# The first network's down projection by Strassen's algorithm in a hybrid encoder step on eight cores

## The chip, the cores and the metric

One Trainium2 chip, one kernel launched once on its 8 cores. The metric is the device time of the slowest core in microseconds (us). Each core has five engines with an in-order queue each: PE (TensorE, matmuls), DVE (VectorE), ACT (ScalarE), POOL (GpSimd) and SP, which here only issues DMAs. They meet through semaphores. Seven cores own 74 of the 512 prompt rows each (with a halo of 16 rows, a window of 90), the eighth owns the 64 sample rows.

## The reference

The model is a two-layer encoder trunk. Layer 0 mixes by a gated recurrence beside selected sparse attention, layer 1 by causal pooling, and each layer stands between two half-step SwiGLU networks:

```
def swiglu(u, wg, wu, wd):
    return (jax.nn.silu(u @ wg) * (u @ wu)) @ wd
...
hp = hp + 0.5 * swiglu(rms_norm(hp, norm_ffn1[l]), ffn1_wg[l], ffn1_wu[l], ffn1_wd[l])
```

D_MODEL is 1024, D_FF 2816, all in float32. This case concerns the product with `wd` of the first network of layer 0 (2816 x 1024), which every core computes for all 528 rows (512 and 16 meta rows, or the sample's), as the mixer behind it reads them all.

## The kernel before

Activations lie feature by row: `resid` is 8 chunks of 128 features by 528 rows (`SLOTS`), the hidden layer 22 chunks. A product of float32 precision is made of three matmul passes: each operand is split into a high part (ACT copies it to the matmul type) and a low part (the operand less its high part). The passes are high by high, weight high by feature low, and weight low by feature high. For weights the unit is a slab: SP loads it into a slot `raw`, ACT writes `w_high` (`high_part`, L576), DVE writes `w_low` (`low_part`, L450), both two slabs ahead of PE, each into one of two buffers, and PE runs the two high passes and then the low one (`unit`).

The first network runs in three stages. Six hidden chunks are computed plainly, then 16 in eight pairs by Strassen's algorithm with seven products each (`block_product`, L1672). Then comes the down projection: 16 slabs of 128 x 1408 (`U_DN1`, 8 output chunks by 2 halves of the hidden chunks), 66 matmuls of 264 columns each (`columns`, L1583). After every second slab DVE adds the bank to `resid` (L1166), ACT writes `x_high` (L584) and a square (L591), DVE writes `x_low` (L977) and POOL adds the square to a running sum (L1507). The hidden chunks' own high and low parts come in the stages before: ACT L638, DVE L1059. Behind the down projection, PE goes on with the mixer's input projection (slab `U_AF`).

Order is written out by hand: each engine's program is one list, and a wait stands where it was written. In the down projection, turn `n` of ACT's list is the high part of slab n+2 and on every second turn the two copies; turn `n` of DVE's is the wait for slab n, the addition, the low part of slab n+2 and `x_low`. SP loads slabs into three slots, each when the low part of the slab before it in that slot is done. POOL's list holds the eight accumulating DMAs of the pairs (L1499), then the square sums.

Of the kernel before, what the change touches and what calls it, by code (L numbers as in the profile page):

```python
# [15 lines left out]
F32 = mybir.dt.float32  # L16
# [6 lines left out]
P = 128  # L23
# [45 lines left out]
DN1_W = FC // 2 * P  # L69

# [9 lines left out]
U_AF = U_DN1 + 2 * DC  # L80
# [23 lines left out]
LB_TURN = 4  # L104
# [45 lines left out]

def raw_slot(n):
# [44 lines left out]
def build(nc, d):  # L196

    with ExitStack() as ctx:
# [35 lines left out]
        with ExitStack() as first:  # L234
# [5 lines left out]
            hid_high = sb("hid_high", [P, FC, SLOTS], F32R, first)  # L240
            hid_low = sb("hid_low", [P, FC, SLOTS], F32R, first)
# [14 lines left out]
        with ExitStack() as fourth:  # L256
# [7 lines left out]
            b_x = sb("b_x", [P, 8, DC // 2, HALF], F32R, fourth)  # L264

# [103 lines left out]

        ps = ctx.enter_context(nc.psum_tensor("ps", [P, 8, 512], F32))  # L370
# [1785 lines left out]
```

## Time and profile before

| | us |
|---|---|
| three runs | 849.6, 852.89, 928.81 (median 852.89) |
| the profiled execution | 847.9, its span 846.1 |
| spans of its eight cores | 837.7 to 846.1 |
| busy in the span: PE, DVE, ACT, POOL | 809.1, 619.7, 486.8, 61.8 |

The profile is of the slowest core, number 6. Busy times are shares of the whole span and say little of a single stage: stage bounds are read from the times at which a line's instructions start and end. A matmul's recorded duration covers its passage through the array; the next one starts earlier, so the pace of PE is the distance between starts.

### The profile page before, as it was taken

How to read it: one execution, taken by the hardware profiler on the slowest of the kernel's cores; microseconds unless marked ns; L12 is line 12 of the kernel's file. 1: busy time of each engine (PE TensorE's matmuls, PEld its weight loads, DVE VectorE, ACT ScalarE, POOL GpSimd, SP SyncE). 2: the span in 40 equal slices, each digit the busy share in tenths (PEclk: the TensorE clock that was granted, in tenths of full speed). 3: DMA queues.
4: the chain of work that ended last, by engine and by line, in shares of the span. 5: the costliest groups of instructions: out<-in, count | busy, mean ns of one | idle time of the engine just before them, and what ended most of it. 6: DMA issues, size and time to landing. Idle time of an engine off the chain costs nothing.

```text
span 846.1 us, 12685 instructions; the slowest of 8 cores (837.7 to 846.1 us)
## 1 busy us (share of the span) xinstructions
PE 809.1 (96%) x5194; PEld 687.3 (81%) x5194; DVE 619.7 (73%) x711; ACT 486.8 (58%) x546; POOL 61.8 (7%) x46
## 2 busy tenths in 40 slices
PE   7999999999999999999999888899999999899995
PEld 7999999999999999999878766666666666566663
DVE  4787988889893334325688966888878888679884
ACT  5534444444453322224978764877877777487772
POOL 0000000000000001001006521100020000200000
PEclk9999999999999999999999989999999999899998
DMA  8333344444445222216634716999999999999970
GB/s 254 113 139 76 101 127 123 125 125 127 112 149 181 75 98 100 87 52 237 215 108 174 236 50 218 334 342 349 349 325 338 347 344 336 335 347 346 336 274 14
DMA packets 28013, 171.76 MB, mean 203 GB/s; under 512 B 3885, under 2 KB 4781, under 8 KB 10676
## 3 DMA queue, kind: packets, MB, share of 16 engines
q1 hardware_dynamic: 26228, 165.71, 57.0%
q0 software_dynamic: 1152, 4.19, 3.1%
q10 hardware_dynamic: 576, 1.05, 0.5%
q8 instruction: 41, 0.67, 0.3%
q14 instruction: 16, 0.13, 0.1%
HBM read 169.56 MB, written 1.39 MB: 202 GB/s over the span
## 4 chain that ended last, share of the span: by engine, by line
PE 74%; DMA 8%; DVE 7%; issue 4%; ACT 3%; POOL 2%; DVEq 0%; SPq 0%; ACTq 0%; POOLq 0%
PE ps L1583 26%; PE ps L1602 25%; PE ps L1672 10%; PE ps L1893 8%; DMA raw<-in_w_up 7%; DVE w_low L450 3%; ACT w_high L576 2%; DMA resid<-in_x 1%; POOL w_low L450 1%; DVE scratch L1102 1%; DVE w_kept L1032 1%; PE ps L1969 1%; DVE raw L1032 1%; DVE bank_kept L1102 1%; PE ps L1921 1%
## 5 line engine op out<-in xcount | busy, mean ns | idle before, releaser
L576 ACT ACTIVATE w_high<-raw 128x1024 fp32r<-128x1024 f32 (+4 forms) x100 | 145.0, 1458 | 117.0 <-PE ps L1583 56.3
L450 DVE TENSOR_TENSOR w_low<-raw,w_high 128x1024 fp32r<-128x1024 f32 (+4 forms) x95 | 161.8, 1706 | 44.1 <-PE ps L1583 33.7
L450 DVE TENSOR_TENSOR w_low<-raw_more,w_high 128x2048 fp32r<-128x2048 f32 x76 | 173.2, 2283 | 11.1 <-ACT w_high L576 10.9
L576 ACT ACTIVATE w_high<-raw_more 128x2048 fp32r<-128x2048 f32 x78 | 149.6, 1919 | 54.8 <-PE ps L1602 19.3
L1602 PE MATMUL ps<-w_high,tok_high 128*90 128x512 f32 x264 | 106.2, 402 | 0.7 <-DVE tok_low L1438 0.7
L1602 PE MATMUL ps<-w_high,tok_low 128*90 128x512 f32 x264 | 104.4, 395 | 0.0
L1602 PE MATMUL ps<-w_low,tok_high 128*90 128x512 f32 x264 | 72.2, 395 | 2.9 <-DVE w_low L450 2.9
L1583 PE MATMUL ps<-hid_low,w_high 128*128 128x264 f32 x352 | 71.4, 284 | 0.0
L1583 PE MATMUL ps<-hid_high,w_high 128*128 128x264 f32 x352 | 71.3, 284 | 0.0
L1672 PE MATMUL ps<-b_x,w_high 128*128 128x264 f32 x512 | 67.3, 284 | 0.0
L1672 PEld LDWEIGHTS ps<-b_x,w_high 128*128 128x128 f32 x512 | 64.2, 188 | 0.0
L1602 PEld LDWEIGHTS ps<-w_low,tok_high 128*90 128x90 f32 x264 | 41.0, 157 | 23.9 <-DVE w_low L450 4.5
L1602 PEld LDWEIGHTS ps<-w_high,tok_high 128*90 128x90 f32 x264 | 41.4, 157 | 19.7 <-issue 1.0
L1583 PE MATMUL ps<-x_high,w_high 128*128 128x264 f32 x256 | 52.4, 286 | 4.8 <-DVE x_low L977 3.8
L1602 PEld LDWEIGHTS ps<-w_high,tok_low 128*90 128x90 f32 x264 | 41.2, 156 | 17.8
L1583 PEld LDWEIGHTS ps<-hid_low,w_high 128*128 128x128 f32 x352 | 54.6, 188 | 0.0
L1583 PEld LDWEIGHTS ps<-hid_high,w_high 128*128 128x128 f32 x352 | 54.3, 188 | 0.0
L1893 PE MATMUL ps<-w_high,hid_t_high 128*90 128x512 f32 x132 | 52.2, 395 | 0.2
L1583 PE MATMUL ps<-x_low,w_high 128*128 128x264 f32 x256 | 52.0, 284 | 0.0
L1893 PE MATMUL ps<-w_high,hid_t_low 128*90 128x512 f32 x132 | 51.8, 392 | 0.0
L634 ACT ACTIVATE scratch<-scratch 128x528 f32<-128x528 f32 x22 | 14.2, 646 | 58.4 <-DVE scratch L1102 47.2
L1583 PE MATMUL ps<-hid_high,w_low 128*128 128x264 f32 x352 | 45.5, 285 | 0.0
(295 smaller groups left out, 1404.6 us busy)
## 6 DMA issues: line engine op xcount, KB each, us to landing
raw_more<-in_w_up SPq DMA_DIRECT2D x52, 1024.0 KB, 32.4
raw<-in_w_up SPq DMA_DIRECT2D x35, 1024.0 KB, 7.0
raw_more<-in_w_dn SPq DMA_DIRECT2D x26, 1024.0 KB, 26.7
raw<-in_w_dn SPq DMA_DIRECT2D x16, 704.0 KB, 4.0
raw<-in_w_dn SPq DMA_DIRECT2D x7, 1024.0 KB, 27.2
resid<-in_x SPq DMA_DIRECT2D x8, 528.0 KB, 9.6
raw<-in_w_up POOLq DMA_DIRECT2D x8, 512.0 KB, 5.6
raw<-in_w_out SPq DMA_DIRECT2D x4, 1024.0 KB, 5.7
```

The source lines that it names most:

```text
L450: ops.tensor_tensor(share(w_low, n), raw(n), share(w_high, n), ALU.subtract) \
L576: a.activation(share(w_high, n), raw(n), ACT.Copy).then_inc(high_done, 1)
L634: a.activation(work[:, 0], work[:, 0], ACT.Silu).then_inc(s["silu_done"], 1)
L1032: v.tensor_tensor(out, a, b, op).then_inc(s["w_summed"], 1)
L1102: v.tensor_tensor(out, kept, pair(product_bank(i, p)), ALU.add).then_inc(s["post_done"], 1)
L1583: ins = mm(ps[:, bank + half, 0:HALF], w[:, m, k], x[:, k_of + k, half * HALF:(half + 1) * HALF], start=(first and k == 0 and i == 0), sto ...
L1602: ins = mm(ps[0:n, bank, 0:w.shape[2]], x[:, k_of + k], w[:, k], start=(first and k == 0 and i == 0), stop=(last and k == w.shape[1] - 1))
L1672: ins = mm(ps[:, product_bank(i, p) + m, 0:HALF], w[:, m, k], b_parts[p][:, j, k], start=(first and k == 0 and j == 0), stop=(last and k = ...
L1893: ins = mm(ps[0:WIN, bank + b, :], x[:, 2 * i + k], w[:, k, b], start=(first and k == 0 and j == 0), stop=(last and k == 1))
L1921: last = transpose(ps[:, 4 + j % 2, i * WIN:(i + 1) * WIN], hid_tok[0:WIN, j % 2, i * P:(i + 1) * P], ident[0:WIN, 0:WIN])
L1969: last = mm(ps[0:WIN, g // 2, g % 2 * 256:(g % 2 + 1) * 256], pooled_t[:, 2 * g + k], w_pool[:, g, k], start=(k == 0), stop=(k == 1))
```

## The change

The down projection goes from 16 slabs of 66 matmuls to seven products (in the order D2, D1, D5, D6, D3, D7, D4) over four pairs of output chunks: 28 slabs of the same size, 33 matmuls each, with one bank per product and pair. The hidden layer is kept whole in float32 (`hid`) and read as four blocks: even and odd chunks by left and right 264 rows. What each engine does now:

- SP loads four blocks of the weights into a ring of four slots, six times, and six times a block A21 into `x_spare`, 34 loads and accumulations of 128 x 1408 in place of 16 loads.
- POOL adds A22 to four of those by accumulating DMAs, computes four sums of feature blocks (`h_sum`, 264 rows by 11 chunks, in pieces of 6 and 5 chunks) and the low parts of five (`h_low_part`, the same two pieces); in the pair stage it computes the low parts of the first two, 16 pieces of one chunk and 2 of three.
- ACT makes the high parts of the five later feature blocks (1584 and 1320 columns), and copies four banks to `u_down`.
- DVE computes 12 sums of weights (`down_sum`, three products by four pairs), the low parts of 28 slabs, and after each product one or two additions from its bank (`post`).

```diff
+        hid_by = hid.rearrange("p (k r) n -> p r k n", r=2)
+        h11, h12 = hid_by[:, 0, :, 0:HALF], hid_by[:, 0, :, HALF:SLOTS]
+        h21, h22 = hid_by[:, 1, :, 0:HALF], hid_by[:, 1, :, HALF:SLOTS]
+        h_of = {D2: h21, D1: h11, D5: h11, D6: h11, D3: h22, D7: h12, D4: h11}
...
+            for q in range(DOWN_PAIRS):
+                wait_low(sync, down(D1, q))
+                load_ring(q, A11)
+            for q in range(2):
+                load_spare(4 + q, q)
+            for q in range(DOWN_PAIRS):
+                sync.wait_ge(s["down_summed"], down_sums_until(D6, q))
+                load_ring(q, A12)
...
-            for n in range(U_DN1, U_AF):
-                high_part(n + 2)
+            def down_high_part(p, q):
+
+                if p == D5:
+                    act.wait_ge(s["s1_in" if q % 2 == 0 else "s1_odd_in"], 16 * (q // 2 + 1 + (PAIRS if q % 2 == 0 else 0)))
+                elif p in SUMMED:
+                    act.wait_ge(s["down_summed"], down_sums_until(p, q))
+                else:
+                    ring_landed(act, p, q)
+                high_part(down(p, q))
+
+            def h_high_part(p, part):
+
+                act.wait_ge(unit_used, down(p - 1, 0))
+                if p != D3:
+                    act.wait_ge(s["h_summed"], {D5: 2, D6: 4, D7: 6, D4: 8}[p])
+                a.activation(h_parts[:, p % 2, 0, K_PARTS[part]], h_of[p][:, K_PARTS[part]], ACT.Copy) \
+                    .then_inc(s["h_high"], 1)
...
+            for j in range(DOWN_UNITS):
+                if j + 2 < DOWN_UNITS:
+                    down_high_part(*divmod(j + 2, DOWN_PAIRS))
...
+                p, q = divmod(j, DOWN_PAIRS)
+                if q == DOWN_PAIRS - 1 and p + 2 < PRODUCTS:
+                    h_high_part(p + 2, 0)
+                if q == 0 and D2 < p < D4:
+                    h_high_part(p + 1, 1)
+                if p == D1:
+                    act.wait_ge(unit_used, down(p, q) + 1)
+                    a.activation(u_down(q), ps[:, j % 8, 0:HALF], ACT.Copy).then_inc(s["u_down_done"], 1)
...
-            for n in range(U_DN1, U_AF):
-                if (n - U_DN1) % 2:
-                    c = (n - U_DN1) // 2
-                    dve.wait_ge(unit_used, n + 1)
-                    dve.wait_ge(resid_in[c // 2], 32)
-                    v.scalar_tensor_tensor(split(resid[:, c]), pair(2 * (c % 3)), 0.5, split(resid[:, c]),
-                                           ALU.mult, ALU.add).then_inc(s["resid_done"], 1)
-                    if c == DC - 1:
-                        x_low_part(1, c)
-                low_part(dve, v, n + 2)
...
+                    dve.wait_ge(s["down_posted"], posts_until(p - 1, q))
+                out = ps[:, (p * DOWN_PAIRS + q) % 8, 0:HALF]
...
+                    add_to(even[:, left], out, 0.5)
+                if p == D5:
+                    add_to(resid[:, 2 * q:2 * q + 2, right], two, 0.5)
+                if p == D6:
+                    dve.wait_ge(s["u_down_done"], q + 1)
+                if p in (D6, D7):
+                    v.tensor_tensor(u_down(q), u_down(q), out, ALU.add).then_inc(s["down_posted"], 1)
+                    dve.wait_ge(s["down_posted"], posts_until(p, q) - 1)
+                if p == D6:
+                    add_to(even[:, right], u_down(q), 0.5)
+                if p == D7:
+                    add_to(split(odd), u_down(q).rearrange("p (o n) -> p o n", o=1).to_broadcast([P, 2, HALF]), 0.5)
...
+            def down_sum(p, q):
+
+                ring_landed(dve, p, q)
+                if p == D6:
+                    wait_low(dve, down(D5, q))
+                    v.tensor_tensor(x_spare[:, q], x_spare[:, q], ring[q], ALU.subtract).then_inc(s["down_summed"], 1)
+                if p == D3:
+                    dve.wait_ge(s["down_summed"], down_sums_until(D6, q))
+                    v.tensor_tensor(ring[q], ring[q], x_spare[:, q], ALU.subtract).then_inc(s["down_summed"], 1)
+                if p == D7:
+                    dve.wait_ge(x_spare_in[4 + q % 2], 16 * (q // 2 + 1))
+                    v.tensor_tensor(ring[q], ring[q], x_spare[:, 4 + q % 2], ALU.subtract).then_inc(s["down_summed"], 1)
+            for j in range(DOWN_UNITS):
+                p, q = divmod(j, DOWN_PAIRS)
+                dve.wait_ge(unit_used, down(p, q) + 1)
...
+                low_part(dve, v, U_DN1 + j + 2)
+                if j < DOWN_UNITS - 1:
+                    post(p, q)
+                e = divmod(j + SUM_AHEAD, DOWN_PAIRS)
+                if e[0] in SUMMED:
+                    down_sum(*e)
+                if j == LB_TURN:
...
+            def h_sum(out, x, y):
+
+                for ks in K_PARTS:
+                    g.tensor_tensor(out[:, ks], x[:, ks], y[:, ks], ALU.subtract).then_inc(s["h_summed"], 1)
+
+            def h_low_part(p):
+
+                for part, ks in enumerate(K_PARTS):
+                    pool.wait_ge(s["h_high"], first_lows[0] + 2 * (p - D5) + part + 1)
+                    g.tensor_tensor(h_parts[:, p % 2, 1, ks], h_of[p][:, ks], h_parts[:, p % 2, 0, ks], ALU.subtract) \
+                        .then_inc(s["h_low"], 1)
+
+            pool.wait_ge(s["hid_done"], FC)
+            pool.wait_ge(s["h_low"], first_lows[0])
+            h_sum(h11, h12, h11)
+            for q in range(DOWN_PAIRS):
+                done, earlier = ("s1_odd_in", 0) if q % 2 else ("s1_in", PAIRS)
+                if q >= 2:
+                    pool.wait_ge(s[done], 16 * (earlier + 1))
+                pool.wait_ge(x_spare_in[q], 16)
+                g.dma_start(x_spare[:, q], d["w_dn1"][4 * q + A22], accum_op=ALU.add).then_inc(s[done], 16)
+            h_low_part(D5)
+            pool.wait_ge(s["h_low"], first_lows[0] + 2)
+            h_sum(h11, h22, h11)
+            h_sum(h12, h22, h12)
+            h_low_part(D6)
+            pool.wait_ge(s["h_low"], first_lows[0] + 4)
+            h_sum(h11, h11, h21)
+            for p in (D3, D7, D4):
+                h_low_part(p)
...
-            for c in range(DC):
...
-                    column_unit(U_DN1 + 2 * c + half, [2 * (c % 3)], hid_parts, FC // 2 * half, half == 0, half == 1)
+            def down_product(p, q):
+
+                def products(w, parts, first, last):
+                    w = w.rearrange("p (k n) -> p k n", n=P)
+                    for k in range(KF):
+                        if p >= D5 and q == 0 and first and k in (0, K_PARTS[1].start):
+                            pe.wait_ge(s["h_low"], FIRST_LOWS + 2 * (p - D5) + 1 + (k > 0))
+                        for j in range(parts):
+                            ins = mm(ps[:, (p * DOWN_PAIRS + q) % 8, 0:HALF], w[:, k], h_parts[:, p % 2, j, k],
+                                     start=(first and k == 0 and j == 0), stop=(last and k == KF - 1))
+                    return ins
+
+                unit(down(p, q), lambda w: products(w, 2, True, False), lambda w: products(w, 1, False, True))
+            for p in range(PRODUCTS):
+                for q in range(DOWN_PAIRS):
...
+                    if p >= D5:
+                        pe.wait_ge(s["down_posted"], posts_until(p - 2, q))
+                        if p - 2 == D1:
+                            pe.wait_ge(s["u_down_done"], q + 1)
+                    down_product(p, q)
```

DVE's program at the four turns around the second half of D5, then D6 (`x_spare` holds a weight sum, `raw`, `tok_spare` are ring slots, `unit_used` says that PE is done with a slab, `high_done` that ACT's high part is there):

```order
L512 TENSOR_TENSOR w_low<-x_spare,w_high 128x1408 [waits unit_used,high_done]
L1319 TENSOR_TENSOR w_kept<-w_kept,ps 128x264 [waits u_down_done,down_posted]
L1300 SCALAR_TENSOR_TENSOR resid<-w_kept,resid 128x264 [waits down_posted]
L1335 TENSOR_TENSOR x_spare<-x_spare,raw 128x1408 [waits low_done_vector,weights_in2]
L512 TENSOR_TENSOR w_low<-x_spare,w_high 128x1408 [waits unit_used,high_done]
L1319 TENSOR_TENSOR w_kept<-w_kept,ps 128x264 [waits u_down_done,down_posted]
L1300 SCALAR_TENSOR_TENSOR resid<-w_kept,resid 128x264 [waits down_posted]
L1338 TENSOR_TENSOR raw<-raw,x_spare 128x1408 [waits down_summed,weights_in0]
L512 TENSOR_TENSOR w_low<-raw,w_high 128x1408 [waits unit_used,high_done]
```

The sum of slab e (L1335, L1338) now stands directly ahead of slab e's low part, which waits for ACT's high part of that sum.

POOL's program behind the pair stage, first before and then as changed:

```order
L1499 DMA raw<-in_w_up 128x1024 [waits w_summed] x8
L1507 ISA
L1507 TENSOR_TENSOR scratch<-scratch 128x528 [waits square_done]
```
```order
L1721 TENSOR_TENSOR hid<-hid 128x6x264 [waits h_low,hid_done]
L1721 TENSOR_TENSOR hid<-hid 128x5x264
L1738 DMA x_spare<-in_w_dn 128x1408 [waits x_spare_in0]
L1738 DMA x_spare<-in_w_dn 128x1408 [waits x_spare_in1]
L1738 DMA x_spare<-in_w_dn 128x1408 [waits x_spare_in2,s1_in]
L1738 DMA x_spare<-in_w_dn 128x1408 [waits x_spare_in3,s1_odd_in]
L1727 TENSOR_TENSOR h_parts<-hid,h_parts 128x1584 [waits h_high]
L1727 TENSOR_TENSOR h_parts<-hid,h_parts 128x1320 [waits h_high]
L1721 TENSOR_TENSOR hid<-hid 128x6x264 [waits h_low]
L1721 TENSOR_TENSOR hid<-hid 128x5x264
```

The feature sums for D6 stand behind D5's low parts, and those behind four DMAs that wait for SP's loads. The square sums now come behind all of it.

ACT's program at the turn from D1 to D5:

```order
L674 ACTIVATE w_high<-x_spare 128x1408 [waits low_done_vector,high_used,s1_odd_in]
L821 ACTIVATE h_parts<-hid 128x1584 [waits h_summed,unit_used]
L844 ACTIVATE bank_kept<-ps 128x264 [waits unit_used]
L674 ACTIVATE w_high<-x_spare 128x1408 [waits low_done_vector,high_used,s1_in]
L821 ACTIVATE h_parts<-hid 128x1320 [waits h_summed,unit_used]
```

D6's feature high part (L821) waits for POOL's sum, and the copy of D1's last bank and D5's high parts stand behind it.

## Rows read from the trace of the kernel before

**Rows 1.** The profile's first part: busy us (share) and instructions of each engine.
```profile
span 846.1 us, 12685 instructions; the slowest of 8 cores (837.7 to 846.1 us)
PE 809.1 (96%) x5194; PEld 687.3 (81%) x5194; DVE 619.7 (73%) x711; ACT 486.8 (58%) x546; POOL 61.8 (7%) x46
```
**Rows 2.** Stretches from:to, length, then busy us of PE, PEld, DVE, ACT, POOL, granted clock, DMA.
```profile
85.00:252.70 167.70, 164.75 (x1347) 163.82 (x1346) 147.93 (x169) 81.76 (x97) 6.06 (x7) 1.00 0.42 122
252.70:381.00 128.30, 128.30 (x1056) 128.30 (x1055) 46.26 (x43) 37.03 (x38) 7.97 (x6) 1.00 0.30 101
```
**Rows 3.** The chain that ended last, from 236 to 400: start, us, what.
```profile
252.76 136.33 PE ps L1583 x1120
```
**Rows 4.** Groups of the stage, 252.7 to 381: busy us, mean ns of one, idle before.
```profile
L450 DVE TENSOR_TENSOR w_low<-raw,w_high 128x1408 fp32r<-128x1408 f32 x16 | 25.9, 1621 | 28.5 <-PE ps L1583 27.4 <-ACT w_high L576 1.1
L576 ACT ACTIVATE w_high<-raw 128x1408 fp32r<-128x1408 f32 x15 | 20.7, 1383 | 62.5 <-PE ps L1583 39.8 <-issue 22.7
L977 DVE SCALAR_TENSOR_TENSOR x_low<-resid,gains,x_high 128x528 fp32r<-128x528 f32 x7 | 11.8, 1681 | 0.0
```
**Rows 5.** DVE in order of time, 268 to 272: start, us, instruction.
```profile
268.86 0.71 DVE L1166 SCALAR_TENSOR_TENSOR resid<-ps,resid 128x528 f32<-128x528 f32 x1 [6.35 <-PE ps L1583]
269.48 1.62 DVE L450 TENSOR_TENSOR w_low<-raw,w_high 128x1408 fp32r<-128x1408 f32 x1
271.01 0.76 DVE L977 SCALAR_TENSOR_TENSOR x_low<-resid,gains,x_high 128x528 fp32r<-128x528 f32 x1
```
**Rows 6.** DVE and POOL in order of time, 285 to 289.
```profile
287.08 1.84 DVE L977 SCALAR_TENSOR_TENSOR x_low<-resid,gains,x_high 128x528 fp32r<-128x528 f32 x1
...
287.02 1.32 POOL L1507 TENSOR_TENSOR scratch<-scratch 128x528 f32<-128x528 f32 x1 [56.05 <-ACT scratch L591]
```
**Rows 7.** ACT, DVE and POOL in order of time, 382 to 386.
```profile
382.07 0.74 ACT L584 ACTIVATE x_high<-resid,gains 128x528 fp32r<-128x528 f32 x1 [2.31 <-DVE resid L1166]
...
382.84 0.77 DVE L977 SCALAR_TENSOR_TENSOR x_low<-resid,gains,x_high 128x528 fp32r<-128x528 f32 x1 [0.81 <-ACT x_high L584]
383.52 2.36 DVE L450 TENSOR_TENSOR w_low<-raw,w_high 128x1040 fp32r<-128x1040 f32 x1
...
383.42 1.37 POOL L1507 TENSOR_TENSOR scratch<-scratch 128x528 f32<-128x528 f32 x1 [14.74 <-ACT scratch L591]
```
**Rows 8.** DVE's low part of 1040 columns without POOL beside it, 394.
```profile
394.37 1.24 DVE L450 TENSOR_TENSOR w_low<-raw,w_high 128x1040 fp32r<-128x1040 f32 x1 [2.27 <-PE ps L1583]
```
**Rows 9.** POOL in order of time, 455 to 500.
```profile
460.87 3.81 POOL L450 TENSOR_TENSOR w_low<-raw,w_high 128x1664 fp32r<-128x1664 f32 x1 [2.36 <-DVE mixer L1209]
464.64 2.06 POOL L1519 TENSOR_TENSOR gate<-gate,mixer 128x1056 f32<-128x1056 f32 x1
...
474.11 0.62 POOL L1536 TENSOR_TENSOR scratch<-mixer 128x256 f32<-128x256 f32 x1
...
497.37 0.51 POOL L1536 TENSOR_TENSOR scratch<-mixer 128x192 f32<-128x192 f32 x1 [3.55 <-DVE mixer L1256]
497.84 0.72 POOL L1537 TENSOR_TENSOR scratch<-mixer 128x192 f32<-128x192 f32 x1
```
**Rows 10.** DVE in order of time, 472 to 499.
```profile
473.63 1.70 DVE L1228 TENSOR_TENSOR smalls<-smalls 128x2 f32<-128x2 f32 x3
475.25 0.15 DVE L1332 TENSOR_TENSOR smalls<-smalls,mixer 128x4 f32<-128x4 f32 x1
...
476.98 0.43 DVE L1255 TENSOR_TENSOR mixer<-scratch,mixer 128x256 f32<-128x256 f32 x1
477.32 0.42 DVE L1256 TENSOR_TENSOR mixer<-scratch,mixer 128x256 f32<-128x256 f32 x1
...
497.33 0.86 DVE L1359 TENSOR_SCALAR late<-late,smalls 90x582 f32<-90x582 f32 x1
```
**Rows 11.** DMA issues: count, KB each, median us from issue to landing.
```profile
raw<-in_w_dn SPq DMA_DIRECT2D x16, 704.0 KB, 4.0
raw<-in_w_up POOLq DMA_DIRECT2D x8, 512.0 KB, 5.6
```
**Rows 12.** In order of time, 236 to 275: a hidden chunk's high and low part.
```profile
239.15 0.65 ACT L638 ACTIVATE hid_high<-scratch 128x528 fp32r<-128x528 f32 x1 [0.15 <-DVE scratch L1055]
240.17 0.70 DVE L1059 TENSOR_TENSOR hid_low<-scratch,hid_high 128x528 fp32r<-128x528 f32 x1
```
**Rows 13.** PE in order of time at 489, and the stretch around it (columns as Rows 2).
```profile
489.04 2.90 PE L1830 MATMUL ps<-ident,gate 128*100 128x128 f32 x12 [4.16 <-ACT late L882]
...
488.00:495.00 7.00, 5.96 (x18) 3.82 (x19) 5.48 (x14) 4.96 (x11) 1.92 (x3) 0.53 0.23 98
```

More of the change, by code:

```diff
@@ L148, in second_of_pair, with down, posts_until, down_sums_until @@
     return 1, PLAIN // 3 + s + 1, product(s - 1, P5) if s else 4
+def down(p, q):
+    return U_DN1 + p * DOWN_PAIRS + q
+def posts_until(p, q):
+    return DOWN_PAIRS * sum(POSTS_OF[e] for e in range(p)) + (q + 1) * POSTS_OF[p]
+def down_sums_until(p, q):
+    return SUMMED.index(p) * DOWN_PAIRS + q + 1
 def raw_slot(n):
@@ L403, in raw @@
                 return pair_raw(first_of_pair(s)[0], p == P2)
+            if U_DN1 <= n < U_AF:
+                p, q = divmod(n - U_DN1, DOWN_PAIRS)
+                return x_spare[:, q] if p in (D5, D6) else ring[q]
             slot = raw_slot(n)[0]
@@ L537, in _ @@
                 load(u0 + n)
-            for name in ("o_mm", "state_done"):
-                sync.wait_ge(s[name], 1)
+            for name, count in (("states_mm", 3), ("state_done", 1)):
+                sync.wait_ge(s[name], count)
             sync.dma_start(d["hgrn"], state_out).then_inc(s["out_p2"], 16)
@@ L974, in x_low_part @@
             def x_low_part(stage, c):
[L976 removed]
+                dve.wait_ge(xh_done, DC * stage + (DOWN_ORDER.index(c) if stage else c) + 1)
                 v.scalar_tensor_tensor(x_low[:, c], resid[:, c], gains[:, stage, c:c + 1], x_high[:, c], ALU.mult,
@@ L1108, in hidden_of_pair @@
                 dve.wait_ge(s["silu_done"], PLAIN + 2 * i + 1 + first)
-                hidden_1()
+                v.tensor_tensor(hid[:, PLAIN + 2 * i + (not first)], work[:, 0], work[:, 1], ALU.mult) \
+                    .then_inc(s["hid_done"], 1)
             for i in range(PAIRS):
@@ new lines, in _ @@
+            add_second_block(0)
+            for i in range(PAIRS):
+                k = PLAIN // 2 + i
+                if i:
+                    first_low_parts(D1, slice(k - 1, k))
+                if i < PAIRS - 1:
+                    add_second_block(i + 1)
+                first_low_parts(D2, slice(k, k + 1))
+                if i == 1:
+                    for p in (D2, D1):
+                        first_low_parts(p, slice(0, PLAIN // 2))
+            first_low_parts(D1, slice(KF - 1, KF))
@@ new lines, in _ @@
+            h_low_part(D5)
[7 more added lines that the diff above has]
+                h_low_part(p)
+            for pos in range(1, DC):
+                pool.wait_ge(s["square_done"], DC + pos + 1)
+                if pos > 1:
+                    pool.wait_ge(s["square_added"], DC - 1 + pos - 1)
+                g.tensor_tensor(rnorm, rnorm, work[:, pos % 2], ALU.add).then_inc(s["square_added"], 1)
@@ L1575, in columns @@
             def columns(out, w, x_parts, k_of, first, last, waits=None):
-                for k in range(w.shape[2]):
+                for pos in range(w.shape[2]):
+                    k = pos
                     if waits is not None:
-                        pe.wait_ge(xl_done, DC * waits + k + 1)
+                        k = DOWN_ORDER[pos]
+                        pe.wait_ge(xl_done, DC * waits + pos + 1)
                     for m, bank in enumerate(out):
@@ L1583, in columns @@
                                 ins = mm(ps[:, bank + half, 0:HALF], w[:, m, k], x[:, k_of + k, half * HALF:(half + 1) * HALF],
-                                         start=(first and k == 0 and i == 0), stop=(last and k == w.shape[2] - 1))
+                                         start=(first and pos == 0 and i == 0), stop=(last and pos == w.shape[2] - 1))
                 return ins
```

315 lines of the change are left out of this document (199 added, 116 removed).

## The prediction, made before the changed kernel ran

> **What bounds the kernel now.** I read the totals first, then one stage by stretches, the chain of waits there, its groups, and single instructions in order of time. By the totals PE is busy 96% of the span and DVE 73% [rows 1]. The stretches are to be read next: in the down projection, from 252.70 to 381.00, PE is busy all of the 128.30 us, DVE only 46.26, ACT 37.03, POOL 7.97 [rows 2]. The chain agrees: 1120 matmuls in 136.33 us with nothing between them [rows 3], which is 0.1217 us each. So PE bounds this stage, with DVE idle for 82 us of it, mostly waiting for PE (27.4 of the 28.5 us before its low parts [rows 4]). In the pair stage ahead of it both are nearly full: 164.75 and 147.93 of 167.70 us [rows 2]. Whatever the change does must show in the stage's length.
>
> **What is taken from PE.** 28 slabs of 33 matmuls are 924 in place of 1056: 132 x 0.1217 = 16.1 us less. A slab then lasts PE 33 x 0.1217 = 4.02 us. Of 852.89 us this is 1.9%; it is all that can be won. (About 2% is what a measurement of this kernel tells from no change.)
>
> **What is put on DVE.** Its list is paced by starts, not durations [rows 5]: a low part of 1408 columns 269.48 to 271.01 = 1.53 us; an addition of 528 columns from a bank 0.62; `x_low` I take at 0.68, from 382.84 to 383.52 [rows 7]; 256 columns between operands in SBUF 0.34 [rows 10]. A weight sum is a tensor_tensor of the low part's shape, so 1.53. The 16 slabs of D5, D6, D3 and D7 are the dense stretch (PE needs 16 x 4.02 = 64.3 us there):
> - low parts 16 x 1.53 = 24.5; sums for three products 12 x 1.53 = 18.4; three `x_low` 2.0;
> - additions: D5 4 x 0.62, D6 4 x 0.8, D3 4 x 0.35, D7 4 x 1.05 = 11.3, of which 6.7 read a bank (264 columns at about half of 528's 0.62);
> - a wait of its own making. The new order puts slab e's sum directly ahead of slab e's low part, and between the two stands ACT's high part of that sum. ACT needs 1.38 us for it [rows 4], and the hand-over costs 0.07 more: DVE stood 0.81 us before `x_low`, for a copy that lasts 0.74 [rows 7]. Nothing else is in DVE's queue there, so 12 x 1.45 = 17.4 us.
>
> Together 56.2 + 17.4 = 73.6 us against PE's 64.3: DVE bounds this stretch by itself, and what waits behind it is PE, for `w_low`.
>
> **What is put on POOL, and what that takes from DVE.** Nine planes of 2904 columns in the stage (four sums, five low parts). No row has this shape. By the nearest, the 1664 columns that start at 460.87, the next at 464.64 [rows 9], a column costs 2.29 ns, a plane 6.65 us; by the 1056 row (2.06) it is 5.67, by the 528 row (1.33, [rows 6]) 7.3. I take 6.65. POOL has the time. The question is what DVE does meanwhile. `x_low` lasts 0.76 us alone [rows 5] and 1.84 when POOL's addition of 1.32 us started 0.06 us before it [rows 6]; the mean of the seven is 1.68 [rows 4]. The low part of 1040 columns lasts 2.36 us beside such an addition [rows 7] and 1.24 without [rows 8]; three additions of two columns last 1.70 us beside POOL's 0.62 [rows 9, 10]. Each time DVE seems to stand for nearly all of POOL's instruction. Additions that read a bank I count as free of it, which no row settles. POOL's instructions here are pieces of 3.0 and 3.6 us, one behind the other, and no row shows DVE's work of this kind beside one so long. The ends: nothing, or all of it. I take all of the instruction, since every row that meets one loses about its length (1.08 of 1.32, 1.12 of 1.37).
>
> The Trainium skill, "SBUF — State Buffer", "Who interferes with whom", says of these ports that they are an exclusive lock: a VectorE instruction with two SBUF inputs and a GpSimd one that reads SBUF exclude each other for the whole instruction. The trace agrees as far as its short instructions go (1.08 of 1.32 us lost [rows 6]); by the rule the loss grows with length, and by a fixed loss per instruction it does not, which is a rival below.
>
> Seven of the nine planes fall into the dense stretch: 7 x 6.65 = 46.6 us. DVE's list has 24.1 us in which it can't be hurt (17.4 waiting for ACT, 6.7 at banks). POOL runs some 39% of the time (46.6 of 46.6 + 73.6), so it meets 39% of those 24.1 us and 9.4 are hidden: 73.6 + 46.6 - 9.4 = 110.8 us.
>
> **ACT's queue.** D6's feature high part waits for POOL's sum, which stands behind D5's low parts and four accumulating DMAs that SP's loads release; D1's last bank copy and D5's high parts of weights stand behind that wait, and for those DVE and PE. I put 5 us on it (0 if POOL is early, 10 if a plane and a half is late): 115.8.
>
> **The rest.** D2 and D1, eight slabs: PE's 32.2 us, and up to a plane (6.65) for POOL's sum for D5 beside DVE's low parts; I take 3, so 35.2. D4: 16.1 us, and about 1 for the seven square sums of 1.33 us [rows 6] that now stand behind all planes: 17. In the pair stage DVE loses 16 low parts of 0.70 [rows 12] and gets POOL's 16 pieces of 264 columns beside it (about 0.66 each by the 528 row): nothing either way, from -3 to +4, with 20 us of DVE's idle time as cover. SP's 18 more transfers of 704 KB: each lands in 4.0 us, an accumulating one of 512 KB in 5.6 [rows 11], at a DMA share of 0.30 now [rows 2]; nothing, as four slots are loaded ahead and a slab now takes over 4 us.
>
> **The sum.** 35.2 + 115.8 + 17 = 168.0 us for the stage, against 128.3: +39.7. The profiled execution took 847.9 us (span 846.1): 887.6. The two runs near it, 849.6 and the median 852.89, lie 1.7 and 5.0 above it, so **890 us** (4.4% over the median). Ends of my own case: planes of 5.67 with all 24.1 us hidden and no wait on ACT give a stage of 32.2 + 89.2 + 16.1 = 137.5, +9 (858); planes of 7.3 with nothing hidden, and 10 on ACT, give 38.8 + 134.7 + 18 = 191.5, +63 (914).
>
> **Rivals.**
> - *POOL costs DVE nothing* (not slower): its pieces fall beside waits and bank additions, or long ones share better than short ones. Then the stage is 32 to 35 + 73.6 + 16 to 17 = 122 to 126, so -6 to -2: 845 to 851. It decides at 2.7 us: if over 6% of POOL's 46.6 us reach DVE, the stage is longer than before; with 19.8 (42%) the 2% are passed. For it: DVE waits 24 us of its list anyway. Against it: rows 6, 7 and 10. Chance 0.09.
> - *A fixed loss per instruction*: 14 pieces x 1.08 [rows 6] = 15.1 us instead of 37.2, and 2 less on ACT: a stage of some 144, +16: 866. Chance 0.13.
> - *POOL is held too.* At 497.84 an addition of POOL's lasted 0.72 us where its like lasted 0.51 [rows 9], beside DVE's 0.86 [rows 10]. If POOL's planes stretch so by 0.2 of 0.51, 46.6 become 65, its sums come late, and ACT, DVE and PE wait in a chain; PE's granted clock was 0.53 behind an idle time of 4.16 us [rows 13], so waits of a plane would cost matmuls too. Some 20 us on top: 905 to 920. Chance 0.14.
> - *The change doesn't do what it says*: the instructions' order shows the products and POOL's planes where the code puts them. 0.01.
>
> The forecast has 0.63, between 862 and 908. Range 862 to 910: below it lie the first rival (0.09) and a little of the others, above it half of the third. Faster by over 2% needs all of PE's gain and more: 0.01. Within 2% (up to 870): the first rival, most of the second, and the low end of mine, 0.21. Slower: 0.78.
>
> **What the changed profile should show.** PE some 112.5 us busy in a stage of about 168; its waits in D5 to D7 on DVE's `w_low` or ACT's `w_high`. DVE's low parts and sums (L512, L1335, L1338) at 1.6 us alone and 3 to 5 beside POOL's L1721 and L1727, which themselves last 3.0 to 3.6. Before a summed slab's low part an idle time of 1.4 on ACT. I am wrong if those durations stay near 1.6 beside POOL (first rival), rise by 1.1 only (second), or if POOL's pieces last well over 3.6 (third); and wrong on the ring of sum, high and low part if that idle time is gone.

## The result

The changed kernel took 896.75 us (median; 896.44 in its fastest run) beside 851.69 for the kernel before on the same chip: a ratio of 1.0522, 95% interval [1.05, 1.0545], slower. One of the four runs of each kernel was far slower (929.42 and 928.81 us) and is left out of the ratio. The profiled execution took 896.83 us, its span is 895.0 on core 5. The spans differ by 48.9 us, and 47.0 of it are the down projection: it now runs from 253.21 to 428.52, 175.3 us in place of 128.3.

Part 1 of the profile after, against [rows 1]:

```profile
span 895.0 us, 12598 instructions; the slowest of 8 cores (882.0 to 895.0 us)
PE 810.9 (91%) x5062; PEld 684.3 (76%) x5062; DVE 704.6 (79%) x741; ACT 510.4 (57%) x568; POOL 154.0 (17%) x86
```

132 matmuls are gone and PE is busy as long as before. The stretches of the stage (D2 and D1; D5; D6 to D7; D4), columns as in [rows 2], say why:

```profile
253.21:295.88 42.67, 33.20 (x267) 32.16 (x265) 27.98 (x18) 16.57 (x17) 20.22 (x10) 0.96 0.90 273
295.88:331.78 35.90, 22.21 (x132) 21.63 (x133) 32.36 (x17) 10.04 (x11) 27.30 (x8) 0.76 0.18 62
331.78:412.60 80.82, 58.67 (x396) 56.67 (x397) 64.09 (x43) 30.36 (x27) 26.03 (x9) 0.87 0.37 125
412.60:428.52 15.92, 15.92 (x134) 15.92 (x133) 12.19 (x16) 7.03 (x7) 2.79 (x2) 1.00 0.40 125
```

Only D4 goes at PE's pace. In D5 DVE is busy 32.36 of 35.90 us, though the same 17 instructions take 11.05 us in the run without POOL's planes (pool_tiny below). And PE's granted clock is 0.76 and 0.87 where it was 1.00: between the level of 2.4 GHz and that of 1.2, since PE stood for several us again and again; 396 matmuls at full clock are 48.2 us, and here they show 58.67. PE's waits in the stage, line by line (us in total, times, the longest):

```profile
PE ps L1949 <- ACT w_high L674: 37.8, 14, 8.9
PE ps L1949 <- DVE w_low L512: 5.5, 2, 3.6
```

ACT is named, but ACT itself waits for DVE, at the weight sums and twice at instructions on four columns:

```profile
ACT w_high L674 <- DVE x_spare L1335: 27.4, 4, 13.0
ACT w_high L674 <- DVE raw L1338: 14.6, 3, 5.6
ACT w_high L674 <- DVE raw L1341: 14.4, 3, 6.6
ACT smalls L850 <- DVE smalls L1158: 11.3, 1, 11.3
ACT smalls L847 <- DVE smalls L1151: 7.5, 1, 7.5
```

These small ones (L1151 to L1165) compute the mixer's gate bounds, and stood at turns 4 to 6 before, 5 to 7 now. DVE and POOL in order of time from 287 to 309:

```profile
287.19 7.08 DVE L1151 TENSOR_TENSOR smalls<-smalls 128x4 f32<-128x4 f32 x1
295.87 3.48 DVE L512 TENSOR_TENSOR w_low<-x_spare,w_high 128x1408 fp32r<-128x1408 f32 x1 [1.60 <-issue]
...
299.61 0.16 DVE L1155 RECIPROCAL smalls<-smalls 128x4 f32<-128x4 f32 x1
299.81 2.44 DVE L1156 TENSOR_TENSOR smalls<-smalls 128x4 f32<-128x4 f32 x1
302.28 3.44 DVE L1157 TENSOR_TENSOR smalls<-smalls 128x4 f32<-128x4 f32 x1
305.76 2.89 DVE L1158 TENSOR_SCALAR smalls<-smalls 128x4 f32<-128x4 f32 x1
...
287.44 6.80 POOL L1727 TENSOR_TENSOR h_parts<-hid,h_parts 128x1584 fp32r<-128x1584 f32 x2
294.32 14.31 POOL L1721 TENSOR_TENSOR hid<-hid 128x1584 f32<-128x1584 f32 x4
```

and the first two of those four pieces of POOL by themselves (count, shortest/median/longest in ns, start of the first and the last):

```profile
L1721 POOL TENSOR_TENSOR hid<-hid x1: 3548/3548/3548, 294.3 to 294.3; 128x1584 f32<-128x1584 f32 x1
L1721 POOL TENSOR_TENSOR hid<-hid x1: 4406/4406/4406, 297.8 to 297.8; 128x1320 f32<-128x1320 f32 x1
```

The first piece ends at 294.32 + 3.55 = 297.87. The low part that DVE had begun at 295.87 ends 1.48 us after that, at 299.35, which is its own time. The second piece lasts 4.41 where its like lasts 2.96, longer by 1.45: it had stood for DVE in turn. The additions and the `TENSOR_SCALAR` behind it end at 302.25, 305.72 and 308.65, each at the end of a piece; the `RECIPROCAL` at 299.61 keeps its 0.16 us. So an addition of 0.16 us can cost what POOL's piece costs.

### The profile page after: what moved, and what is told of

It is laid out like the page before. It is cut to its first block, busy times and chain, and to the rows that moved or that the text cites. A ratio compares the mean times of both kernels' runs of the same rounds, so it can differ in the third digit from the quotient of the medians.

```text
span 895.0 us, 12598 instructions; the slowest of 8 cores (882.0 to 895.0 us)
## 1 busy us (share of the span) xinstructions
PE 810.9 (91%) x5062; PEld 684.3 (76%) x5062; DVE 704.6 (79%) x741; ACT 510.4 (57%) x568; POOL 154.0 (17%) x86
## 3 DMA queue, kind: packets, MB, share of 16 engines
q0 software_dynamic: 1728, 7.08, 4.4%
q10 hardware_dynamic: 576, 1.05, 0.5%
## 4 chain that ended last, share of the span: by engine, by line
PE 36%; DMA 8%; ACT 3%; issue 3%; DVE 3%; POOL 2%; DVEq 0%; ACTq 0%; POOLq 0%
PE ps L1848 22%; PE ps L2154 4%; DMA raw_more<-in_w_up 4%; DMA raw<-in_w_up 4%; PE ps L1829 3%; PE ps L1949 2%; DVE w_low L512 2%; ACT w_high L674 1%; POOL w_low L512 1%; PE ps L2230 1%; PE ps L2182 0%; POOL gate L1763 0%; PE ps L2109 0%; PE ps L2091 0%; PE ps L2078 0%
## 5 line engine op out<-in xcount | busy, mean ns | idle before, releaser
L674 ACT ACTIVATE w_high<-raw 128x2048 fp32r<-128x2048 f32 (+4 forms) x99 | 143.7, 1459 | 102.5 <-PE ps L1829 19.9
L512 DVE TENSOR_TENSOR w_low<-raw,w_high 128x1024 fp32r<-128x1024 f32 (+4 forms) x94 | 164.6, 1754 | 39.0 <-ACT w_high L674 22.4
L674 ACT ACTIVATE w_high<-raw_more 128x2048 fp32r<-128x2048 f32 x78 | 149.7, 1920 | 56.8 <-PE ps L1848 15.9
L1949 PE MATMUL ps<-h_parts,w_high 128*128 128x264 f32 x616 | 91.6, 311 | 39.7 <-ACT w_high L674 37.8
L1949 PEld LDWEIGHTS ps<-h_parts,w_high 128*128 128x128 f32 x616 | 87.2, 213 | 42.7 <-issue 41.1
L1848 PEld LDWEIGHTS ps<-w_high,tok_low 128*90 128x90 f32 x264 | 41.2, 156 | 17.8
L1949 PE MATMUL ps<-h_parts,w_low 128*128 128x264 f32 x308 | 44.6, 295 | 5.6 <-DVE w_low L512 5.5
L512 POOL TENSOR_TENSOR w_low<-raw,w_high 128x2048 fp32r<-128x2048 f32 (+1 forms) x5 | 21.3, 4258 | 159.9 <-ACT w_high L674 97.7
L1949 PEld LDWEIGHTS ps<-h_parts,w_low 128*128 128x128 f32 x308 | 41.9, 201 | 6.3 <-DVE w_low L512 6.3
```

The costliest lines, as they stand in the source:

```text
L512: ops.tensor_tensor(share(w_low, n), raw(n), share(w_high, n), ALU.subtract) \
L674: a.activation(share(w_high, n), raw(n), ACT.Copy).then_inc(high_done, 1)
L1848: ins = mm(ps[0:n, bank, 0:w.shape[2]], x[:, k_of + k], w[:, k], start=(first and k == 0 and i == 0), stop=(last and k == w.shape[1] - 1))
L1949: ins = mm(ps[:, (p * DOWN_PAIRS + q) % 8, 0:HALF], w[:, k], h_parts[:, p % 2, j, k], start=(first and k == 0 and j == 0), stop=(last and ...
```

## Experiments

All are edits of the changed kernel; the times are compared as ratios to the kernel before on the same chip, since the chips differ (850 to 875 us for the kernel before). By product, from PE's first matmul of each to the next's, in the profiled execution:

| run | ratio to before [interval] | D2 | D1 | D5 | D6 | D3 | D7 | D4 | stage |
|---|---|---|---|---|---|---|---|---|---|
| PE's pace alone | | 16.1 | 16.1 | 16.1 | 16.1 | 16.1 | 16.1 | 16.1 | 112.5 |
| the change | 1.0522 [1.05, 1.0545] | 18.9 | 23.7 | 35.9 | 26.5 | 26.4 | 28.0 | 15.9 | 175.3 |
| pool_tiny | 0.9998 [0.9982, 1.0013] | 16.4 | 16.0 | 15.9 | 20.7 | 21.0 | 22.2 | 15.9 | 128.2 |
| ahead4 | 1.0316 [1.0301, 1.0332] | 18.9 | 23.1 | 35.1 | 20.7 | 21.3 | 21.5 | 17.2 | 157.9 |
| tiny_ahead | 0.9801 [0.9769, 0.9832] | 16.4 | 16.1 | 16.1 | 16.0 | 15.9 | 16.0 | 15.9 | 112.5 |
| lb_late | 1.0461 [1.044, 1.0482] | 20.1 | 17.1 | 28.1 | 31.9 | 26.5 | 27.9 | 17.0 | 168.7 |
| lb_ahead | 1.0297 [1.0269, 1.0325] | 20.1 | 17.2 | 28.0 | 28.4 | 21.3 | 21.5 | 18.4 | 154.8 |
| no_reload | 1.0516 [1.0489, 1.0543] | 20.1 | 21.1 | 36.0 | 26.3 | 26.4 | 28.0 | 16.8 | 174.7 |
| pieces | 1.0399 [1.0373, 1.0426] | 16.5 | 22.8 | 37.8 | 22.7 | 22.8 | 21.1 | 19.5 | 163.3 |
| dve_planes | 1.0077 [1.0062, 1.0092] | 16.4 | 16.7 | 21.1 | 20.2 | 21.2 | 20.7 | 18.9 | 135.2 |
| dve_lb_ahead | 0.9982 [0.9964, 1.0] | 16.5 | 16.0 | 15.9 | 17.9 | 21.4 | 17.9 | 19.8 | 125.5 |
| accum | 0.9947 [0.9924, 0.9969] | 16.4 | 16.7 | 16.2 | 17.8 | 21.8 | 18.9 | 17.0 | 124.8 |
| accum3 | 0.9918 [0.9903, 0.9934] | 16.5 | 16.0 | 15.9 | 16.9 | 16.2 | 19.6 | 19.8 | 121.0 |

**POOL's planes cut down (pool_tiny).** POOL's 18 instructions keep 8 columns of one chunk each; the rest of the planes is left out.

```diff
                 for ks in K_PARTS:
-                    g.tensor_tensor(out[:, ks], x[:, ks], y[:, ks], ALU.subtract).then_inc(s["h_summed"], 1)
+                    ks = slice(ks.start, ks.start + 1)
+                    g.tensor_tensor(out[:, ks, 0:8], x[:, ks, 0:8], y[:, ks, 0:8], ALU.subtract).then_inc(s["h_summed"], 1)
```

The low parts were cut the same way.

> The changed kernel in which POOL's 18 pieces of feature sums and low parts work on 8 columns of one chunk instead of 5 or 6 whole chunks; the rest of these planes is left out, so D5 to D4 are computed with stale low parts. All waits and the order stay. Theory X (a DVE instruction on SBUF operands stands while POOL's runs): the stage falls to 32 + 3 (D2, D1) + 74 (D5 to D7, DVE's own list with the ring's waits) + 16 (D4) = 125 us, the time to about 846 (842 to 856). Rival, a fixed loss per instruction of POOL: as 18 instructions stay, little changes, 880 to 896. Rival, the late loads hold the stage: 875 or more.

851.3 us. 45 us of the change's time are POOL's planes, though no wait and no instruction was taken away. DVE shows where they go: its 91 instructions of the stage are the same in both kernels, and they are busy 136.61 us with the planes and 86.42 without. A fixed loss per instruction would have stayed with the 18 that were left: that rival falls. What is left, 128.2 us, has this shape (D2 to D5, D6 to D7, D4):

```profile
251.94:300.32 48.38, 48.20 (x398) 47.99 (x397) 27.07 (x34) 26.60 (x27) 8.27 (x17) 1.00 0.93 294
300.32:364.19 63.87, 52.01 (x398) 50.01 (x397) 47.16 (x43) 30.02 (x27) 6.94 (x9) 0.97 0.45 153
364.19:380.11 15.92, 15.92 (x135) 15.92 (x133) 12.19 (x16) 7.32 (x8) 2.77 (x2) 1.00 0.34 115
```

PE's pace through D5, at a DMA share of 0.93, so the loads alone hold nothing. Then 63.87 us for 12 slabs, 5.32 each, with DVE busy only 47.16.

**The ring broken (ahead4, and with POOL cut down, tiny_ahead).** The ring is the chain of sum on DVE, high part on ACT and low part on DVE, which the prediction counted at 1.45 us a slab. In the changed kernel it shows as an idle time of 1.50 us between a sum and its low part:

```profile
349.69 1.61 DVE L1335 TENSOR_TENSOR x_spare<-x_spare,raw 128x1408 f32<-128x1408 f32 x1
352.80 1.62 DVE L512 TENSOR_TENSOR w_low<-x_spare,w_high 128x1408 fp32r<-128x1408 f32 x1 [1.50 <-issue]
```

```diff
-SUM_AHEAD = 3
+SUM_AHEAD = 4
```

> The changed kernel with SUM_AHEAD 4 instead of 3: a slab's weight sum stands one turn earlier in DVE's list, so that the low part behind it is that of the slab before. Theory R (the ring sum on DVE, high part on ACT, low part on DVE): the 12 idle times of 1.50 us before the summed slabs' low parts go, a turn without POOL falls from about 5.0 to 5.4 us to PE's 4.02, and the time falls by about 12 us (8 to 16), to 884. Rival: DVE was waiting for POOL's pieces anyway and the waits only change places: 0 to -4 us.

877.0 us, by the ratios 17.5 less than the changed kernel and more than the 8 to 16 expected. None of the 12 idle times of 1.50 us is left in D6 to D7. D6, D3 and D7 lose 5.8, 5.1 and 6.5 us, 17.4 in all, which is 12 times the ring's whole wait (1.45), not only the part of it that was over PE's pace.

> As the run with POOL's planes cut to 8 columns (what it leaves out is the same), with SUM_AHEAD 4. If the ring alone holds D6, D3 and D7 there (63.9 us for 12 slabs against PE's 48.2), they fall to 49 to 52 us, the stage to about 114, and the time to 837 (835 to 841): PE's whole saving appears. Rival: DVE's own instructions (low part 1.53, sum 1.53, additions 0.35 to 1.05) or late loads hold it, and the time stays at 846 or more.

833.98 us, a little under the 835 to 841 expected. POOL's planes and the ring together account for the whole loss of the stage, which now takes PE's 112.5 us to the tenth.

```profile
252.32:364.86 112.54, 112.36 (x926) 111.98 (x925) 86.97 (x91) 64.14 (x61) 21.86 (x28) 1.00 0.74 234
```

**The small instructions moved (lb_late, lb_ahead).** `LB_TURN` 24 instead of 5, alone and with `SUM_AHEAD` 4.

> The changed kernel with one number edited: the small instructions for the mixer's bounds (DVE on 128 x 4, and ACT between them) come at turns 24 to 26 (D4) instead of 5 to 7. Theory L: each of these small DVE instructions stands until the end of a feature plane's piece on POOL (7.08, 2.44, 3.44, 2.89 us in the changed trace), ACT waits for them in its queue (7.51 and 11.33 us) and so D5's weights come late; PE lost 6.35 and 8.86 us there and ran at a lower clock behind it. Then D5 falls from 35.9 us to 25 to 28 and the time by about 9 (5 to 14), to 887. Rival: ACT would stand at that place anyway, for POOL's sum of D6 (ready at about 302) or for the late loads, and the time stays within 3 us of 896.

889.51 us, 7 less (5 by the ratios). D1 and D5 lose 6.6 and 7.8 us, as the theory has it, but D6 gets 5.4 back. ACT's rows show what stood behind:

```profile
301.89 1.52 ACT L821 ACTIVATE h_parts<-hid 128x1584 fp32r<-128x1584 f32 x1 [12.99 <-POOL hid L1721]
303.32 0.37 ACT L844 ACTIVATE bank_kept<-ps 128x264 f32<-128x264 f32 x1
303.59 1.37 ACT L674 ACTIVATE w_high<-x_spare 128x1408 fp32r<-128x1408 f32 x1
```

This is the wait on POOL's sum that the prediction put into ACT's queue; the small instructions had only hidden it, by standing in the same place. The rival was half right.

> The changed kernel with both edits, SUM_AHEAD 4 and the bounds' small instructions at turns 24 to 26. If the two causes are separate, their gains add (7 and 20 us): 869 (867 to 872). Rival: the D5 stall that the second one takes away comes back as a wait for POOL's sums, or both had removed the same wait: 873 to 877.

875.47 us, ratio 1.0297 beside 1.0316 for ahead4: the gains don't add. In D5 and D6 DVE and POOL now take turns, DVE's instructions of 1.6 us lasting 3.8 to 5.0:

```profile
307.18 3.85 DVE L1335 TENSOR_TENSOR x_spare<-x_spare,raw 128x1408 f32<-128x1408 f32 x1
310.95 5.03 DVE L512 TENSOR_TENSOR w_low<-x_spare,w_high 128x1408 fp32r<-128x1408 f32 x1
...
309.50 9.38 POOL L1727 TENSOR_TENSOR h_parts<-hid,h_parts 128x1584 fp32r<-128x1584 f32 x2
```

POOL's low part of two pieces takes 9.38 us there, and 6.80 at 287.44 above. The same 60 us of POOL's work come due whatever stands first.

**Late loads (no_reload).** SP loads block A11 a second time into slots that hold it already; the four loads are left out.

```diff
-            for q in range(DOWN_PAIRS):
-                wait_low(sync, down(D1, q))
-                load_ring(q, A11)
             for q in range(2):
                 load_spare(4 + q, q)
```

> The changed kernel without SP's second load of block A11 into each ring slot (four transfers of 704 KB that bring what lies there since D1). Rival theory M, that late transfers set the D1 to D5 part: ACT's waits of 4.29 and 2.81 us for the ring and POOL's of 10.71, 4.95 and 3.48 us for the spare blocks shrink, POOL's low part for D5 starts before 280 instead of at 287.44, D5 starts 5 us sooner, and the time falls by 5 us or more, to 891 or less. Theory X with the bounds' small instructions: they meet POOL's pieces a little earlier and wait as long; the time falls by 0 to 3 us.

911.39 us beside 866.71, 1.0516: the change's own ratio. D1 gets 2.6 us shorter and D2 1.2 longer; D5 stays at 36.0. The four reloads are no cause of the loss. The run doesn't settle what the other transfers cost beside POOL's planes, as POOL's longest wait for one, 10.71 us, is still 9.82; with the planes cut down and all transfers in place (pool_tiny) PE kept its pace through D5.

**POOL's planes in small pieces (pieces).** 11 instructions of 264 columns for each plane.

> The changed kernel with each of POOL's planes in 11 instructions of 264 columns instead of two of 1584 and 1320; same columns, same order. Theory X (exclusion for as long as an instruction runs): no DVE instruction stands longer than about 0.7 us for POOL, but each one can, and POOL's pieces stand for DVE's in turn and last 1.2 to 2.2 us instead of 0.66; D5's small instructions no longer wait 7 us. POOL's sums and low parts come later. Time 880 to 900. Rival, a fixed loss of about 1.1 us per instruction of POOL: 99 instructions instead of 18 add up to 80 us, 950 or more.

884.53 us, in the range, but one sentence of the expectation is wrong: that no DVE instruction would stand longer than 0.7 us.

```profile
287.78 8.85 DVE L512 TENSOR_TENSOR w_low<-x_spare,w_high 128x1408 fp32r<-128x1408 f32 x1 [2.49 <-ACT w_high L674]
...
306.67 13.17 DVE L1163 TENSOR_SCALAR smalls<-smalls 128x4 f32<-128x4 f32 x1
...
287.14 8.00 POOL L1730 TENSOR_TENSOR h_parts<-hid,h_parts 128x264 fp32r<-128x264 f32 x11
295.22 16.92 POOL L1722 TENSOR_TENSOR hid<-hid 128x264 f32<-128x264 f32 x22
312.10 7.71 POOL L1730 TENSOR_TENSOR h_parts<-hid,h_parts 128x264 fp32r<-128x264 f32 x11
```

The low part that began at 287.78 ends at 296.63, 1.49 us after the train of eleven (295.14). The 0.17 us of L1163 last until the third train is over, at 319.8, while POOL goes on at 0.70 to 0.77 us a piece, where its shortest sum took 0.74.

**The planes on DVE (dve_planes, dve_lb_ahead).** Sums and low parts become DVE instructions at set turns, and leave POOL (the sum for D7 now comes ahead of D6's). dve_lb_ahead adds the two edits of lb_ahead:

```diff
+            planes = {0: [("sum", D5, 0)], 1: [("sum", D5, 1)], 2: [("sum", D7, 0)], 3: [("sum", D7, 1)],
+                      4: [("low", D5, 0)], 5: [("low", D5, 1)], 6: [("sum", D6, 0), ("sum", D6, 1)],
+                      8: [("low", D6, 0)], 9: [("low", D6, 1)], 12: [("low", D3, 0)], 13: [("low", D3, 1)],
+                      16: [("low", D7, 0)], 17: [("low", D7, 1)], 14: [("sum", D4, 0)], 15: [("sum", D4, 1)],
+                      20: [("low", D4, 0)], 21: [("low", D4, 1)]}
...
+                for what, of, part in planes.get(j, ()):
+                    (h_sum if what == "sum" else h_low_part)(of, part)
```

> The changed kernel with all four feature sums and five low parts moved from POOL to DVE (two pieces each, spread over the turns: the sums for D5 and D7 in D2, low part D5 and sum D6 in D1, the rest in D5 to D7). By the durations seen (1.53 us for 1408 columns) a plane costs DVE 3.15 us. Theory X: DVE is better off with a plane of its own than with 6.65 us of exclusion by POOL; four planes lie in D2's and D1's idle time, five add 15.7 us to DVE's 74 in D5 to D7: stage about 141, time 862 (855 to 872). Rival (POOL takes work off DVE, as it would without exclusion): 9 x 3.15 = 28 us more than the changed kernel, 920.

856.69 us: 40 us less by giving DVE nine planes more to do. A piece costs it 1.80 and 1.52 us, and at the old place the small instruction lasts 0.16:

```profile
284.01 0.16 DVE L1151 TENSOR_TENSOR smalls<-smalls 128x4 f32<-128x4 f32 x1
...
298.47 1.80 DVE L1357 TENSOR_TENSOR h_parts<-hid,h_parts 128x1584 fp32r<-128x1584 f32 x1
...
303.87 1.52 DVE L1357 TENSOR_TENSOR h_parts<-hid,h_parts 128x1320 fp32r<-128x1320 f32 x1
```

> POOL's nine planes on DVE, SUM_AHEAD 4, the bounds' small instructions at turns 24 to 26. DVE's list in D5 to D7 is then 56 us and five planes of 3.15, 72 us, against PE's 64: stage about 122, time 843 (838 to 847), a little under the kernel before (850). Rival: the ring's waits were already covered where a plane stands between sum and low part, and only D5's 5 us come back: 850 to 854.

848.56 us, 0.9982: over the 838 to 847 expected, and near the rival's 850 to 854. In D3 the second low part of D3, D4's sum and the first low part of D7 lie among D3's low parts and the weight sums, and D3 takes 21.4 us where PE needs 16.1.

**Less for DVE to do (accum, accum2, accum3).** Beside what dve_lb_ahead has: D6's sum is turned round, so D3's is an accumulating DMA, and the reloads go.

```diff
-                    v.tensor_tensor(x_spare[:, q], x_spare[:, q], ring[q], ALU.subtract).then_inc(s["down_summed"], 1)
-                if p == D3:
-                    dve.wait_ge(s["down_summed"], down_sums_until(D6, q))
-                    v.tensor_tensor(ring[q], ring[q], x_spare[:, q], ALU.subtract).then_inc(s["down_summed"], 1)
+                    v.tensor_tensor(x_spare[:, q], ring[q], x_spare[:, q], ALU.subtract).then_inc(s["down_summed"], 1)
...
+            for q in range(DOWN_PAIRS):
+                done, earlier = ("s1_odd_in", 0) if q % 2 else ("s1_in", PAIRS)
+                pool.wait_ge(s[done], 16 * (earlier + q // 2 + 2))
+                wait_low(pool, down(D6, q))
+                g.dma_start(x_spare[:, q], d["w_dn1"][4 * q + A12], accum_op=ALU.add).then_inc(s[done], 16)
```

> The seven products with the work put where the runs so far point: the nine feature planes on DVE; the bounds' small instructions in D4; D6's weight sum turned round (A11 less the sum of D5, and the bank subtracted), so that D3's sum is one more accumulating DMA of POOL's queue and not a DVE instruction; D7's four sums at turns 14 to 17, away from their slabs' low parts; A11 stays in the ring for D1, D6 and D7 instead of being loaded three times. DVE's list in D5 to D7: low parts 24.5, eight sums 12.2, additions 11.3, x_low 2, five planes 15.8, together 65.8 us against PE's 64.3, without ring and without POOL's pieces. If those three were all that stood between the seven products and PE's pace, the stage is 114 to 118 us and the time 838 (834 to 842), 1.4% under the kernel before. Rival: turn by turn DVE is late where planes lie, or the accumulating DMAs land late, and it stays at 846 or more.

863.04 us beside 866.71 for the kernel before: 0.9947, close to the rival (846 of 850 us would be 0.995). One long wait of PE was left, 4.67 us, for D7's first low part:

```profile
342.36 2.98 PE L1944 MATMUL ps<-h_parts,w_high 128*128 128x264 f32 x12 [4.67 <-DVE h_parts L1347]
```

> The kernel of the run before (planes on DVE, D3's sums by accumulating DMA, D7's sums early, the bounds late) with one order edited: D7's two low parts at turns 16 and 17, D4's feature sum at 18 and 19, instead of the other way round. If the 4.67 us that PE waited for D7's first low part (and the lower clock behind it) was the one loss left, the stage is 113 to 117 us and the ratio to the kernel before falls from 0.995 to 0.982 to 0.988. Rival: D4's sum, now later, holds ACT's queue and the loss only moves: 0.992 to 0.997.

870.34 us beside 874.83, for which no interval could be given: inconclusive. On the core with the longest span the 4.67 us were gone, and 2.03 us had come for ACT's high part of D7's second slab, as the rival says.

> Again one order edited: D7's low parts at turns 16 and 17, D4's feature sum at 17 and 18 and the last of D7's weight sums at 18, so that the sum is ready before ACT's high part of it stands in the queue. If the 2 to 3 us that PE stood for ACT's high part of D7's second slab were the one loss left, the stage is 113 to 116 us at a full clock and the ratio to the kernel before 0.980 to 0.988. Rival: DVE, now some 3 us late by turn 18, delays D7's low parts by as much, and the ratio stays at 0.992 to 0.997.

843.87 us beside 851.24: 0.9918 [0.9903, 0.9934]. That is under the kernel before by 0.8%, clear of noise but less than the 2% at which a kernel counts as faster, and short of the 0.980 to 0.988 expected. The stage is 121.0 us:

```profile
252.18:373.16 120.98, 114.79 (x926) 112.50 (x925) 107.41 (x103) 63.78 (x61) 17.65 (x14) 1.00 0.62 167
```

DVE is busy 107.41 of it. The loss lies in D7 and D4 (19.6 and 19.8): PE waits for DVE's low parts there (1.87 us the longest, in D7) and stands 1.84 us at the end of D4. That the planes at turns 16 to 18 make DVE late agrees with its list, which has no gap from 325 to 343; no run moved them again to show it.

## Why the prediction came out as it did

- **PE's 16.1 us**: right. Where nothing else holds PE (tiny_ahead), the stage takes the 112.5 us of the text.
- **The ring**: it showed as 12 idle times of 1.50 us (1.45 forecast), and by itself eats all that PE saves: 0.9998 with POOL cut down.
- **DVE's list, 73.6 us for D5 to D7**: too short by 6. Without POOL's planes D5 to D7 took 79.8. The step pooled 16 slabs, but D5's slabs have no sums of their own and go at PE's pace (15.9 us) while the other 12 take 63.9; one can't lend the other its time. By products the sum would have been 65 for the 12 and 16.1 for D5, 81.
- **POOL's plane, 6.65 us**: 3.55 and 2.96 in the cleanest sum, 6.80 in the low part. **The whole instruction is lost**, not a fixed price: the weight sum at 339.05 below ends 1.48 us after POOL's piece (338.30 + 3.68 = 341.98), and `resid` at 346.96 ends 0.29 after its (349.47).

```profile
339.05 4.41 DVE L1335 TENSOR_TENSOR x_spare<-x_spare,raw 128x1408 f32<-128x1408 f32 x1
...
346.50 0.42 DVE L1319 TENSOR_TENSOR w_kept<-w_kept,ps 128x264 f32<-128x264 f32 x1
346.96 2.80 DVE L1300 SCALAR_TENSOR_TENSOR resid<-w_kept,resid 128x264 f32<-128x264 f32 x1
...
338.30 3.68 POOL L1727 TENSOR_TENSOR h_parts<-hid,h_parts 128x1584 fp32r<-128x1584 f32 x1 [11.83 <-ACT h_parts L821]
346.15 3.32 POOL L1727 TENSOR_TENSOR h_parts<-hid,h_parts 128x1320 fp32r<-128x1320 f32 x1 [4.17 <-ACT h_parts L821]
```

  The addition from a bank between them (346.50) lasts its 0.42 us beside POOL, which no row had settled. The rule of the Trainium skill, "SBUF — State Buffer", "Who interferes with whom", agrees in both points: an exclusive lock for the whole instruction, and none against an instruction with at most one SBUF input outside the modes in which DVE takes both pairs of ports. L1151's 7.08 us, through two pieces, go beyond one instruction.
- **37.2 us from POOL in D5 to D7**: 116.7 less 79.8 is 36.9 with ACT's queue, for which 5 had been added: 42.2 forecast. It is not spread as forecast: D6 to D7 lose only 16.9, since POOL had done much of its work while D5 stood; D5 loses 20.0.
- **ACT's queue, 5 us, and 3 us in D2 and D1**: the step that failed. It had ACT wait for POOL's sum. What it waited for were DVE's small instructions, 7.5 and 11.3 us [rows 10 had shown three of that size in 1.70 us beside POOL]; the text named neither them nor their place, and D2 and D1 took 42.7 in place of 35.2 (37.3 with the small instructions moved, lb_late). The wait that was named is real, 13 us long, and comes to light once they move.
- **D4**: 15.9 (17). **Pair stage and loads at nothing**: the stage begins 0.5 us later than before, and in pool_tiny, with the same transfers, PE kept its pace through D5.
- **The rivals**: POOL for nothing is refuted by 45 us, the fixed price by the rows above. Of the third a part is there: PE's granted clock in D5 was 0.76, and POOL's second piece stood 1.45 us for DVE; the sum had no term for it, and no run separates what it cost.

So 168.0 against 175.3 us, 890 against 896.75: two steps were short, by 6 (D5 pooled) and 7.5 (D2 and D1), POOL's with ACT's was long by 5, and D4 by 1. The main mechanism, POOL holding DVE, was right, and near in size though not in place. That the total came within 7 us is in part luck: errors of some 13.5 and 6.5 us went against each other.

## What to carry to other kernels

Before work goes from DVE to POOL, compare what it costs DVE itself (3.2 us a plane by its starts) with what POOL's instruction will hold (6.5 to 7.0): an engine that stands beside another's instruction has not been relieved, and even a small instruction in its list can pay the full price (7.08 us for 0.16). In a list that one engine works off in order, look for the place where it makes something, another engine works on it, and it then waits for that at once; one turn more between the two was worth 17 us here. And add up by the stretches that hold one bound each: idle time in one product does not pay for work in the next.

## What the runs showed of the hardware

- DVE can be held through many of POOL's instructions, not one: 8.85 us for a low part of 1.62 beside eleven of 0.73, 13.17 for a `TENSOR_SCALAR` of 0.17. In other places (299.81 to 308.65 above) DVE got in between every two, and in the run of the eleven pieces itself a low part at 258.73 lasted only 2.17 beside the train that began at 256.57. What decides it is open.
- Not only instructions with two inputs in SBUF were held: the `TENSOR_SCALAR` on 128 x 4 (L1158) lasted 2.89 us where it lasts 0.17 without POOL, while an addition from a bank (0.42 us at 346.50) and a `RECIPROCAL` on 128 x 4 (0.16 at 299.61) were not held at all.
